# Low parts alternating between GpSimd and VectorE in an attention stage, with weight slabs in halves and loaded later

### Which function is being tuned?

```python
z = rmsnorm(x, g_mix) @ w_in
gb, gc, xc, q, k, v, f_logit = split(z)          # 512 each, f_logit: 8 heads
y_conv = gb * causal_dwconv(gc * xc, w_conv)     # 3 taps
F = cumsum(log_sigmoid(f_logit + b_f))
y_attn = softmax(q @ k.T / 8 + F[t] - F[s], causal) @ v   # 8 heads of 64
x = x + concat(rmsnorm(y_conv), rmsnorm(y_attn)) @ w_o
u = causal_dwconv(rmsnorm(x, g_ffn) @ w_up, w_ffn_conv)
a, g = split(u)                                  # 2816 each
return rmsnorm(x + (silu(g) * a) @ w_down, g_final)
```

### What does the change do?

GpSimd's groups in a head go from five (0, 2, 4, 5, 6) to four (0, 2, 4, 6), VectorE's from three to four. The low parts of the three slabs made during attention are cut in halves, two slots apart, two slots later than before: at slots 9 and 11, 17 and 19, 25 and 27 instead of 7, 15 and 23. Of the six output-projection slabs loaded ahead of head 3's tiles three stay; the other three, and the three that were loaded ahead of head 7's wide tiles, are loaded after all of the attention's tiles.

```diff
+        self.first_half_split = m.sem("w_first_half_split")
...
+    def low_half(self, pool, s, half, no):
+
+        _, raw, hi, lo = self.views(s)
+        cs = slice(C // 2 * half, C // 2 * (half + 1))
+        pool.wait_ge(self.hi_ready, s + 1)
+        if half:
+            pool.wait_ge(self.first_half_split, no + 1)
+        self.nc.gpsimd.tensor_tensor(lo[:, cs, :], raw[:, cs, :], hi[:, cs, :].bitcast(F32), ALU.subtract) \
+            .then_inc(self.split if half else self.first_half_split, 1)
...
-    HELPED = (0, 2, 4, 5, 6)
+    HELPED = (0, 2, 4, 6)
...
-    SLAB_SLOTS = (GROUPS - 1, 2 * GROUPS - 1, 3 * GROUPS - 1)
+    SLAB_SLOTS = (GROUPS + 1, 2 * GROUPS + 1, 3 * GROUPS + 1)
+    SLAB_HALF_GAP = 2
+    O_FIRST = 3
...
-            for n in range(FIRST_O, FIRST_O + RAW):
+            for n in range(FIRST_O, FIRST_O + O_FIRST):
                 slabs.load(sp, KV_SLABS + n)
...
-                if h == HEADS - 3:
-                    for n in own_slabs[-len(SLAB_SLOTS):]:
-                        slabs.load(sp, KV_SLABS + n + RAW)
                 if h + 2 < HEADS:
                     load_wide(h + 2)
+            for n in range(FIRST_O + O_FIRST, FIRST_O + RAW):
+                slabs.load(sp, KV_SLABS + n)
+            for n in own_slabs[-len(SLAB_SLOTS):]:
+                slabs.load(sp, KV_SLABS + n + RAW)
...
-                if n in SLAB_SLOTS:
-                    slabs.low(pool, KV_SLABS + own_slabs[SLAB_SLOTS.index(n) - len(SLAB_SLOTS)])
+                for half in range(2):
+                    if n - SLAB_HALF_GAP * half in SLAB_SLOTS:
+                        no = SLAB_SLOTS.index(n - SLAB_HALF_GAP * half)
+                        slabs.low_half(pool, KV_SLABS + own_slabs[no - len(SLAB_SLOTS)], half, no)
```

### Where does the old version spend its time?

One profiled execution on the slowest core, in us unless ns is written; L12 is line 12 of the kernel. 1 busy time (PEld: TensorE's weight loads), 2 busy tenths in 40 slices (PEclk: granted clock), 3 DMA queues, 4 the chain that ended last, 5 costly groups with the idle time before them and its releaser, 6 DMA issues. The chain is left out here.

```text
span 593.9 us, 10982 instructions; the slowest of 8 cores (588.0 to 593.9 us)
## 1 busy us (share of the span) xinstructions
PE 569.1 (96%) x4246; PEld 541.7 (91%) x4246; DVE 349.7 (59%) x602; ACT 308.5 (52%) x498; POOL 267.2 (45%) x161
## 2 busy tenths in 40 slices
PE   6999999999999999999979989999999999999995
PEld 5889799799998998888979989999999999999995
DVE  2785675365615726776787855587555545554554
ACT  4827144044142525077957777587555455555533
POOL 5451030030007869176644462788655655565401
PEclk9999999999999999998989999999999999999997
DMA  8675532633656798999969970484945534654001
GB/s 222 210 213 178 177 142 107 177 115 135 175 216 142 173 232 212 227 278 214 217 166 211 274 145 3 151 296 149 299 183 206 210 142 182 213 185 165 7 2 71
DMA packets 50844, 104.23 MB, mean 176 GB/s; under 512 B 5532, under 2 KB 25660, under 8 KB 50652
## 3 DMA queue, kind: packets, MB, share of 16 engines
q1 hardware_dynamic: 50504, 103.26, 60.4%
q10 hardware_dynamic: 288, 0.27, 0.1%
HBM read 84.32 MB, written 19.19 MB: 174 GB/s over the span
## 5 line engine op out<-in xcount | busy, mean ns | idle before, releaser
L207 POOL TENSOR_TENSOR w_lo<-w_raw,w_hi 128x1024 fp32r<-128x1024 f32 (+1 forms) x69 | 167.5, 2438 | 139.6 <-ACT w_hi L200 124.1
L200 ACT ACTIVATE w_hi<-w_raw 128x1024 fp32r<-128x1024 f32 (+1 forms) x72 | 75.2, 1057 | 49.9 <-PE psum L86 40.6
L84 PE MATMUL psum<-h_hi,w_hi 128*128 128x258 f32 x352 | 99.9, 284 | 0.0
L85 PE MATMUL psum<-h_lo,w_hi 128*128 128x258 f32 x352 | 99.4, 282 | 0.0
L86 PE MATMUL psum<-h_hi,w_lo 128*128 128x258 f32 x352 | 99.0, 281 | 0.0
L1076 POOL TENSOR_TENSOR p_lo<-p_sb,p_hi 128x516 fp32r<-128x516 f32 x37 | 49.0, 1329 | 55.4 <-ACT p_hi L1221 55.2
L84 PE MATMUL psum<-w_hi,x_hi 128*128 128x260 f32 x256 | 72.8, 284 | 0.6 <-DVE w_lo L398 0.6
L86 PE MATMUL psum<-w_hi,x_lo 128*128 128x260 f32 x256 | 72.3, 283 | 0.0
L85 PE MATMUL psum<-w_lo,x_hi 128*128 128x260 f32 x256 | 72.2, 282 | 0.0
L85 PEld LDWEIGHTS psum<-h_lo,w_hi 128*128 128x128 f32 x352 | 66.7, 189 | 0.0
L86 PEld LDWEIGHTS psum<-h_hi,w_lo 128*128 128x128 f32 x352 | 66.3, 188 | 0.0
(11 more groups left out here) (201 smaller groups left out, 1522.7 us busy)
## 6 DMA issues: line engine op xcount, KB each, us to landing
w_raw<-in_w_up SPq DMA_DIRECT2D x44, 512.0 KB, 5.8
dn_raw<-in_w_down SPq DMA_DIRECT2D x22, 512.0 KB, 4.2
v_d<-v_st SPq DMA_DIRECT2D x16, 512.0 KB, 2.9
w_raw<-in_w_own SPq DMA_DIRECT2D x16, 512.0 KB, 7.6
v_h<-v_d SPq DMA_DIRECT2D x8, 1024.0 KB, 10.2
x_raw<-in_x_chunks SPq DMA_DIRECT2D x15, 512.0 KB, 8.8
k_hi_d<-k_hi SPq DMA_DIRECT2D x16, 256.0 KB, 2.7
k_lo_d<-k_lo SPq DMA_DIRECT2D x16, 256.0 KB, 3.2
```

The source lines that it names most:

```text
L84: nc.tensor.matmul(out, l_hi, r_hi, start=start and n == 0, stop=False)
L85: nc.tensor.matmul(out, l_hi, r_lo, start=False, stop=False)
L200: self.nc.scalar.activation(hi, raw, ACT.Copy).then_inc(self.hi_ready, 1)
L207: self.nc.gpsimd.tensor_tensor(lo, raw, hi.bitcast(F32), ALU.subtract).then_inc(self.split, 1)
```

### How fast was the old version?

| what | value |
|---|---|
| time, median of 3 runs (lowest to highest) | 596.26 us (593.21 to 599.81) |
| the profiled execution's own time | 595.6 us |
| its span, slowest core (core 2) | 593.9 us |
| spans of the cores | 588.0 to 593.9 us |
| TensorE busy | 569.1 us, 96% |
| VectorE busy | 349.7 us, 59% |
| ScalarE busy | 308.5 us, 52% |
| GpSimd busy | 267.2 us, 45% |
| `p_lo` on GpSimd (L1076) | 37 of 1329 ns |
| slab low parts on GpSimd (L207) | 69 of 2438 ns |

### Faster or slower?

Change in run time: -1.3%.

The changed kernel takes 588.7 us (median of 4 runs, 587.77 to 589.63). Its ratio to the kernel before is 0.9873, with a 95% interval of 0.9828 to 0.9919: 7.6 us less than the 596.26 us given ahead of the change. A fourth execution of the kernel before, 593.86 us, brings its median to 595.06 us; 29 later ones have a median of 595.55 us. Medians in this document are of runs in the chip's fast state; the kernel with only the halves and the one with halves and four groups each had one slow run of ten besides (598.94 and 635.42 us). In the profiled executions the spans of the eight cores lay between 588.0 and 593.9 us before, and between 584.0 and 586.0 us after. The fastest core gained 4.0 us and the slowest 7.9 us, so the cores also came closer together.

The account below looks back on a forecast made before the run. TensorE, busy 96% of the span, was taken to set the time. Gains of 3.5 us (maxima), 3.4 us (transfers) and about 2.5 us (clock), less 1.4 us, gave 8 us net: 588 us, between 583 and 594.

Parts of the forecast that it names:

- VectorE's low part beside GpSimd's slab: Attention stage: VectorE's 4.08 us low part beside GpSimd's 2.40 us slab makes the next maximum late; 3.5 us expected back.
- The transfers: Attention stage: waits of 2.0 us for head 7's tiles and 1.4 us for a query row vanish; 3.4 us.
- The clock: TensorE's granted clock falls around the attention stage's stops, a loss of 5.2 us; about 2.5 us expected back.
- The term that was mis-sized: Attention stage: VectorE takes over seven low parts of 0.69 us, some beside GpSimd's; 1.4 us taken off the gain.
- The way to a slower kernel: VectorE slowed in every head, maxima late eight times, late slabs delay output projection: 601 us; slower by over 1%, 0.06.

### Why was the prediction right in its total, and where a term was off?

The prediction was 588 us, a net gain of 8 us from stops of TensorE in the attention stage; measured were 588.7 us and a ratio of 0.9873 (0.9828 to 0.9919).

**The main cause.** TensorE stopped for two things: for VectorE's running maxima, which came late behind GpSimd's weight slabs, and for transfers that were queued behind weight loads. Two parts of the change removed these stops. Six slab loads went behind the attention's transfers, and the slabs' low parts (value minus rounded high part) were cut in halves and moved two slots later. Moving the loads alone gave 592.24 us (ratio 0.9944), halving alone 592.43 us (0.9944), and the two without the cut of GpSimd's groups 585.85 us (0.9833), less than the change itself. Each alone leaves the other's stop on some core, and the slowest core sets the time. With only the halves the fastest core ran 583.1 us, but another waited 6.8 us for transfers and ran 592.5 us; with only the loads no core waited for a transfer, but maxima still cost 5.7 to 7.0 us by core.

| what was changed | median us | ratio (95%) | waits for maxima, us by core | waits for transfers, us by core |
|---|---|---|---|---|
| nothing (before) | 596.26 | 1 | 5.0 to 6.3 | 0 to 3.4 |
| loads late | 592.24 | 0.9944 (0.9923 to 0.9964) | 5.7 to 7.0 | 0 |
| halves | 592.43 | 0.9944 (0.9908 to 0.998) | 1.9 to 2.2 | 0 to 6.8 |
| four groups | 592.29 | 0.9953 (0.9922 to 0.9985) | 3.9 to 5.0 | 0 to 3.7 |
| halves, four groups | 593.89 | 0.9989 (0.9955 to 1.0023) | 2.8 to 3.4 | 0 to 2.6 |
| loads late, four groups | 589.6 | 0.9884 (0.9848 to 0.9919) | 4.7 to 5.1 | 0 to 0.2 |
| loads late, halves | 585.85 | 0.9833 (0.9801 to 0.9865) | 1.9 | 0 to 1.0 |
| all three, the change | 588.7 | 0.9873 (0.9828 to 0.9919) | 3.0 | 0 |

The waits are those of one profiled execution of each kernel, 246 to 372 us. By the medians the late loads gain in all four pairs of rows, 2.7 to 6.6 us. With late loads the halves gain 6.4 us beside five groups but only 0.9 us beside four, which the intervals do not tell from nothing.

**VectorE's low part beside GpSimd's slab.** The prediction put the longest stop, 3.5 us, on a low part that took 4.08 us beside a 2.40 us slab, and expected 3.5 us back. The mechanism is confirmed: VectorE's longest low part fell to 1.36 us, and TensorE's waits for maxima from 6.3 us (core 2 before) to 3.0 us on every core, 3.3 us back. That the size fits is in part luck. Besides the 3.5 us wait two shorter ones went too (0.69 and 0.27 us, each right behind a low part of 2.2 us), 4.5 us together, and three new ones, 1.1 us, came in their place.

**The transfers.** The prediction expected 3.4 us from the two transfer waits of the slowest core. Confirmed: with the loads alone moved they were gone on all eight cores. What it did not see is that they differ by core, from 0 to 3.4 us, and so count through the slowest core. Which core that is changes from run to run: in 29 runs of the kernel before, each of the eight was the slowest at least once. The runs without a trace show the spread too: on average over a kernel's runs the slowest core ran 5.9 to 7.7 us longer than the fastest in the four kernels with the loads early, and 2.8 to 4.3 us in the four with the loads late.

**The clock.** The prediction counted 2.5 of a possible 5.2 us. Granted clock fell after TensorE had stopped: 0.79 in the 8 us that begin 0.9 us before the 3.5 us stop ends, and 0.72 in the 6 us behind the 2.0 us wait for head 7's tiles, on the slowest core of before. At 1.00 that is the higher of the two levels, 2.4 GHz, and below it a part of the stretch ran at 1.2 GHz.

```profile
300.00:308.00 8.00, 7.10 (x46) 7.02 (x47) 6.29 (x13) 4.43 (x9) 1.30 (x1) 0.79 0.50 125
...
352.00:358.00 6.00, 5.93 (x37) 5.93 (x38) 2.81 (x6) 3.68 (x7) 3.49 (x4) 0.72 0.04 9
```

(Columns: stretch, length, busy time of TensorE, weight load, VectorE, ScalarE, GpSimd, granted clock, DMA share, GB/s.) After the change this core ran at 1.00 through the attention stage. From its first wait for a maximum there (ending at 248.46 us before, 247.64 after) to its last wait for a low part (ending at 365.91 and 355.71) the stage became 9.4 us shorter, of which 3.3 + 2.0 + 1.4 = 6.7 us are waits. The 2.7 us left are about the clock's share, found by subtraction, and close to the 2.5 us counted.

**The term that was mis-sized.** The prediction took 1.4 us off, without a working, for the seven low parts of 0.69 us that VectorE takes over, some of them beside GpSimd's. Undoing that step alone gave 585.85 us instead of 588.7 us, so it cost about 2.9 us by the medians (the ratios' intervals overlap); the mean span over all cores and runs differs by 2.0 us (583.1 against 585.2 us). The part of it that is traced did not come from GpSimd: the low part of group 5 shares slots 23, 31 and 39 with a 0.68 us reciprocal on VectorE, the next maximum is late, and TensorE waits 0.37 to 0.39 us in each. These three waits, 1.1 us, are shown, and they stand in all four kernels with four groups and in none with five; the rest is not traced. Cutting the groups does help while slabs are whole (592.29 us alone): GpSimd then meets a slab without a backlog, and VectorE's longest low part is 2.15 us instead of 2.82 to 4.08 us. With halves and late loads in place the cut gained nothing and brought the three waits.

**The way to a slower kernel** that the prediction named, maxima late more often and six late slabs holding up the output projection, did not come about: TensorE waited six times for a maximum on the slowest core, before and after, the six loads were issued from 340 to 346 us on the slowest core of after, and TensorE was busy for 108.0 of the 108 us from 372 to 480 us.

### What carries over to other kernels?

On a multi-core metric, read the waits of every core: a wait that all cores share sets the level, a wait that differs by core sets the slowest one, and repairing one of them can show little until the other is repaired too. Where two engines take turns on long instructions, cut the long one so that the other's turn comes before its deadline. Move work to an idle engine slot by slot, not by its share of busy time: VectorE was 59% busy, yet three of the seven slots that received a low part already held a reciprocal, and TensorE waited in each of the three.

### What did the runs show of the hardware?

VectorE's subtraction of two SBUF tensors made little progress beside GpSimd's: it ended 0.56 us after GpSimd's last instruction, against 0.69 us alone. A waiting VectorE instruction did not always get the next turn: on four cores it waited through two GpSimd instructions in a row (4.06 to 4.08 us), on the other four through one (2.82 to 2.87 us), in the same program. With only the loads moved it was seven cores (4.05 to 4.12 us) and one (2.85 us). What decides the turn is not shown.
